# One chunk of the output projection's operands split in the stage before it, and four pairs of mLSTM roots taken as one pair

### What is the reference?

```python
def _layer(x, norm_g, w_in, w_out, ...):
    h = _rmsnorm(x, norm_g)
    proj = h @ w_in
    ...
    y_a = _merge(_swa_attention(q_a, k_a, v_a, sinks)) * jax.nn.silu(za)      # 384 columns
    h_m = _mlstm(...)
    h_m = _rmsnorm(h_m, mlstm_norm_g[:, None, :])                             # the "roots"
    y_b = _merge(h_m).astype(x.dtype) * jax.nn.sigmoid(om) * jax.nn.silu(zm)  # 384 columns
    y_c = _merge(_stick_breaking(...)).astype(x.dtype) * jax.nn.silu(zs)      # 256 columns
    y = jnp.concatenate([y_a, y_b, y_c], axis=-1)
    return x + y @ w_out
```

### What does the change do?

Four tiles `lead_w_hi`, `lead_w_lo` (128 x 1024) and `lead_y_hi`, `lead_y_lo` (128 x 512) are allocated in the stick stage. At its third unit from the end ScalarE writes the high part of y's chunk 0, at the next one the high part of the weights' chunk 0. VectorE writes both low parts after its last scan and ahead of the last `stick_y`. The projection takes these tiles as its chunk 0 and its loops on ScalarE and VectorE begin with chunk 1; the four semaphores of the splits now live across both stages. The weights' parts become one tile for each chunk in place of one tile for all. Apart from this, the four small tiles of the mLSTM norm become slices of one, and the roots are one logarithm and one exponential over all 16 columns, taken after the last sum. An unused tile of 48 columns sits ahead of the new ones.

```diff
+class LeadChunk:
+    def __init__(self, sb):
+        self.w_hi, self.w_lo = (sb(n, [P, D_MODEL], F32R) for n in ("lead_w_hi", "lead_w_lo"))
+        self.y_hi, self.y_lo = (sb(n, [P, OWN_TOKENS], F32R) for n in ("lead_y_hi", "lead_y_lo"))
...
-        m_small = [sb(f"m_small{j}", [P, 4, H]) for j in range(OWN)]
+        m_all = sb("m_small", [P, OWN, 4, H])
+        m_small = [m_all[:, j] for j in range(OWN)]
+        sb("unused", [P, 48])
+        lead = LeadChunk(sb)
...
-                def root(j):
-                    act.wait_ge(m_summed, j + 1)
-                    if j == 0:
-                        act.wait_ge(local_in, 3 * 16)
-                    nc.scalar.activation(m_small[j][:, RSTD, :], m_small[j][:, SS, :], ACT.Ln, scale=1.0 / D, bias=eps[:]).then_inc(rooted, 1)
-                    act.wait_ge(rooted, 2 * j + 1)
-                    nc.scalar.activation(m_small[j][:, RSTD, :], m_small[j][:, RSTD, :], ACT.Exp, scale=-0.5).then_inc(rooted, 1)
+                def roots():
+                    act.wait_ge(m_summed, OWN)
+                    act.wait_ge(local_in, 3 * 16)
+                    nc.scalar.activation(m_all[:, :, RSTD, :], m_all[:, :, SS, :], ACT.Ln, scale=1.0 / D, bias=eps[:]).then_inc(rooted, 1)
+                    act.wait_ge(rooted, 1)
+                    nc.scalar.activation(m_all[:, :, RSTD, :], m_all[:, :, RSTD, :], ACT.Exp, scale=-0.5).then_inc(rooted, 1)
...
                     take(u + 2)
+                    if u == UNITS - 3:
+                        act.wait_ge(wy_done, OWN)
+                        nc.scalar.activation(lead.y_hi[:], y[:, 0, :], ACT.Copy).then_inc(y_hi_done, 1)
+                    if u == UNITS - 2:
+                        act.wait_ge(w_out_in, 16 * W_EARLY)
+                        nc.scalar.activation(lead.w_hi[:], heads.weight_parts()[0], ACT.Copy).then_inc(w_hi_done, 1)
...
+                dve.wait_ge(y_hi_done, 1)
+                nc.vector.tensor_tensor(lead.y_lo[:], y[:, 0, :], lead.y_hi[:].bitcast(F32), ALU.subtract).then_inc(split, 1)
+                dve.wait_ge(w_hi_done, 1)
+                nc.vector.tensor_tensor(lead.w_lo[:], heads.weight_parts()[0], lead.w_hi[:].bitcast(F32), ALU.subtract).then_inc(w_done, 1)
                 stick_y(1)
...
-                for i, k in enumerate(ORDER):
+                for i, k in list(enumerate(ORDER))[1:]:
```

More of the change, by code:

```diff
@@ L1463, in load_heads, with stick_and_local @@
             queue.dma_start(dst[:], self.A[src].rearrange("(h d) t -> d h t", d=ML_DIM)).then_inc(self.head_in, 16)
-def stick_and_local(nc, A, own, cols, snap, inputs, heads, w_out_in):
+OUT_SEMS = ("y_hi_done", "w_hi_done", "split", "w_done")
+class LeadChunk:
+    def __init__(self, sb):
+        self.w_hi, self.w_lo = (sb(n, [P, D_MODEL], F32R) for n in ("lead_w_hi", "lead_w_lo"))
+        self.y_hi, self.y_lo = (sb(n, [P, OWN_TOKENS], F32R) for n in ("lead_y_hi", "lead_y_lo"))
+def stick_and_local(nc, A, own, cols, snap, inputs, heads, w_out_in, out_sems):
     H, D, E = ML_HEADS, ML_DIM, ML_DIM + 1
@@ L1502, in stick_and_local @@
     M_SUM = {11: 0, 16: 1, 19: 2, 22: 3}
-    M_ROOT = {22: (0, 1, 2, 3)}
+    M_ROOTS = 22
     M_NORM = {25: 0, 28: 1, 30: 2, 32: 3}
@@ L1526, in stick_and_local @@
         m_sq = sb("m_sq", [P, H, D])
-        m_small = [sb(f"m_small{j}", [P, 4, H]) for j in range(OWN)]
+        m_all = sb("m_small", [P, OWN, 4, H])
+        m_small = [m_all[:, j] for j in range(OWN)]
         MDEN, MRDEN, SS, RSTD = range(4)
+        sb("unused", [P, 48])
+        lead = LeadChunk(sb)
+        y_hi_done, w_hi_done, split, w_done = (out_sems[n] for n in OUT_SEMS)
         z_ps, t_ps, o_ps = ps("z_ps", [P, HALVES, W]), ps("t_ps", [P, HALVES, KEY_TILES, P]), ps("o_ps", [P, OWN_TOKENS])
@@ L1637, in _ @@
                             weigh_window(j)
-                        for j in M_ROOT.get(u, ()):
-                            root(j)
+                        if u == M_ROOTS:
+                            roots()
                         act.preload_act_table_set("sigmoid_and_others")
@@ L1850, in norm @@
                 def norm(j):
-                    dve.wait_ge(rooted, 2 * (j + 1))
+                    dve.wait_ge(rooted, 2)
                     nc.vector.tensor_tensor(h_sb[j][:], h_sb[j][:], m_small[j][:, RSTD, :].unsqueeze(2).to_broadcast([P, H, D]), ALU.mult).then_inc(normed, 1)
@@ L1910, in _, with project @@
                         stick_y(0)
+                dve.wait_ge(y_hi_done, 1)
+                nc.vector.tensor_tensor(lead.y_lo[:], y[:, 0, :], lead.y_hi[:].bitcast(F32), ALU.subtract).then_inc(split, 1)
+                dve.wait_ge(w_hi_done, 1)
+                nc.vector.tensor_tensor(lead.w_lo[:], heads.weight_parts()[0], lead.w_hi[:].bitcast(F32), ALU.subtract).then_inc(w_done, 1)
                 stick_y(1)
-def project(nc, A, own, w_raw, w_out_in):
+    return lead
+def project(nc, A, own, w_raw, w_out_in, lead, out_sems):
     HALVES, N = 2, 512
@@ L1923, in project @@
         w_raw = w_raw + [sb(f"w_raw{k}", [P, D_MODEL])[:] for k in range(len(w_raw), KC)]
-        w_hi, w_lo = (sb(n, [P, KC, D_MODEL], F32R) for n in ("w_hi", "w_lo"))
-        y_hi, y_lo = ([sb(f"{n}{b}", [P, OWN_TOKENS], F32R) for b in range(RING)] for n in ("y_hi", "y_lo"))
+        w_hi, w_lo = ([first[:]] + [sb(f"{n}{i}", [P, D_MODEL], F32R)[:] for i in range(1, KC)] for n, first in (("w_hi", lead.w_hi), ("w_lo", lead.w_lo)))
+        y_hi, y_lo = ([first] + [sb(f"{n}{b}", [P, OWN_TOKENS], F32R) for b in range(1, RING)] for n, first in (("y_hi", lead.y_hi), ("y_lo", lead.y_lo)))
         x = [sb(f"x{j}", [P, D_MODEL]) for j in range(OWN)]
         out_ps = ps("out_ps", [P, OWN, HALVES, N])
-        w_hi_done, w_done, y_hi_done, split, multiplied, added, stored = (sem(n) for n in (
-            "w_hi_done", "w_done", "y_hi_done", "split", "multiplied", "added", "stored"))
+        y_hi_done, w_hi_done, split, w_done = (out_sems[n] for n in OUT_SEMS)
+        multiplied, added, stored = (sem(n) for n in ("multiplied", "added", "stored"))
         w_in, x_in = [sem(f"w_in{b}") for b in range(2)], sem("x_in")
@@ L1956, in _ @@
                         act.wait_ge(w_in[part_of(i)], 3 * 16)
-                    nc.scalar.activation(w_hi[:, i, :], w_raw[i], ACT.Copy).then_inc(w_hi_done, 1)
+                    nc.scalar.activation(w_hi[i], w_raw[i], ACT.Copy).then_inc(w_hi_done, 1)
             @block.tensor
@@ L1962, in products @@
                     c, b = slice(half * N, (half + 1) * N), i % RING
-                    nc.tensor.matmul(out_ps[:, j, half, :], y_hi[b][:, qcols(j)], w_hi[:, i, c], start=(i == 0), stop=False)
-                    nc.tensor.matmul(out_ps[:, j, half, :], y_hi[b][:, qcols(j)], w_lo[:, i, c], start=False, stop=False)
-                    return nc.tensor.matmul(out_ps[:, j, half, :], y_lo[b][:, qcols(j)], w_hi[:, i, c], start=False, stop=(i == KC - 1))
+                    nc.tensor.matmul(out_ps[:, j, half, :], y_hi[b][:, qcols(j)], w_hi[i][:, c], start=(i == 0), stop=False)
+                    nc.tensor.matmul(out_ps[:, j, half, :], y_hi[b][:, qcols(j)], w_lo[i][:, c], start=False, stop=False)
+                    return nc.tensor.matmul(out_ps[:, j, half, :], y_lo[b][:, qcols(j)], w_hi[i][:, c], start=False, stop=(i == KC - 1))
                 def wait_split(i):
@@ L1996, in _ @@
                     dve.wait_ge(w_hi_done, i + 1)
-                    nc.vector.tensor_tensor(w_lo[:, i, :], w_raw[i], w_hi[:, i, :].bitcast(F32), ALU.subtract).then_inc(w_done, 1)
+                    nc.vector.tensor_tensor(w_lo[i], w_raw[i], w_hi[i].bitcast(F32), ALU.subtract).then_inc(w_done, 1)
                 for j in range(OWN):
@@ L2033, in build @@
         w_out_in = sem("w_out_in")
+        out_sems = {n: sem(n) for n in OUT_SEMS}
         with ExitStack() as first:
@@ L2046, in build @@
             inputs.allocate(nc, late, range(KEYS_AHEAD, KEY_RING))
-            stick_and_local(nc, A, own, cols, snap, inputs, heads, w_out_in)
-        project(nc, A, own, heads.weight_parts(), w_out_in)
+            lead = stick_and_local(nc, A, own, cols, snap, inputs, heads, w_out_in, out_sems)
+        project(nc, A, own, heads.weight_parts(), w_out_in, lead, out_sems)
 def ranges(*parts):
```

### What did one profiled run look like?

How to read it: one execution, slowest core, us unless ns; L and a number is a source line. 1 busy time by engine, 2 the same in 40 slices (tenths; PEclk the granted TensorE clock), 3 DMA queues, 4 the chain that set the end, 5 groups by cost and what they waited for, 6 DMA issues and landing times. The chain is left out here.

```text
span 894.9 us, 13641 instructions; the slowest of 8 cores (887.1 to 894.9 us)
## 1 busy us (share of the span) xinstructions
PE 847.9 (95%) x5598; PEld 749.8 (84%) x5598; DVE 488.9 (55%) x762; ACT 362.9 (41%) x546; POOL 56.6 (6%) x91
## 2 busy tenths in 40 slices
PE   5889998999999999999999799999998999989798
PEld 4789998899898998988989789898886777767586
DVE  3746655544564455635523362583334987978642
ACT  4444434333352433524311451422234674576430
POOL 1200000000000000000000000300000211000000
PEclk9989999899999999999999999999997999989899
DMA  6432431435142351333312631445664821410242
GB/s 203 131 117 73 130 117 61 127 118 184 65 142 104 118 182 65 130 115 118 119 60 90 214 100 49 156 157 205 222 213 109 257 72 37 93 62 2 69 167 94
DMA packets 68679, 108.43 MB, mean 121 GB/s; under 512 B 10309, under 2 KB 50250, under 8 KB 66698
## 3 DMA queue, kind: packets, MB, share of 16 engines
q1 hardware_dynamic: 68618, 107.57, 37.5%
HBM read 71.57 MB, written 32.57 MB: 116 GB/s over the span
## 5 line engine op out<-in xcount | busy, mean ns | idle before, releaser
L605 PE MATMUL a_tok_ps<-a_wt_hi,a_h_hi 128*128 128x264 f32 (+1 forms) x512 | 160.8, 314 | 3.8 <-POOL a_wt_lo L413 3.1
L607 PE MATMUL a_tok_ps<-a_wt_hi,a_h_lo 128*128 128x264 f32 (+1 forms) x512 | 159.4, 311 | 0.0
L606 PE MATMUL a_tok_ps<-a_wt_lo,a_h_hi 128*128 128x264 f32 (+1 forms) x512 | 159.3, 311 | 0.0
L591 PE MATMUL a_chan_ps<-a_h_hi,a_wc_hi 128*128 128x512 f32 (+1 forms) x400 | 143.9, 360 | 7.2 <-DVE a_h_lo L185 4.0
L593 PE MATMUL a_chan_ps<-a_h_hi,a_wc_lo 128*128 128x512 f32 (+1 forms) x400 | 140.8, 352 | 0.0
L592 PE MATMUL a_chan_ps<-a_h_lo,a_wc_hi 128*128 128x512 f32 (+1 forms) x400 | 140.6, 352 | 0.0
L605 PEld LDWEIGHTS a_tok_ps<-a_wt_hi,a_h_hi 128*128 128x128 f32 x512 | 97.4, 190 | 4.6 <-POOL a_wt_lo L413 3.5
L606 PEld LDWEIGHTS a_tok_ps<-a_wt_lo,a_h_hi 128*128 128x128 f32 x512 | 97.5, 190 | 0.3
L607 PEld LDWEIGHTS a_tok_ps<-a_wt_hi,a_h_lo 128*128 128x128 f32 x512 | 97.3, 190 | 0.0
L591 PEld LDWEIGHTS a_chan_ps<-a_h_hi,a_wc_hi 128*128 128x128 f32 x400 | 77.6, 194 | 17.8 <-DVE a_h_lo L185 4.2
L1890 DVE TENSOR_TENSOR_SCAN s_left<-s_stay,s_carry,s_zero 128x513 f32<-128x513 f32 x64 | 80.5, 1302 | 17.0 <-ACT s_stay L1586 17.0
(11 more groups left out here) (252 smaller groups left out, 1345.4 us busy)
## 6 DMA issues: line engine op xcount, KB each, us to landing
a_xt<-in_x_view SPq DMA_DIRECT2D x15, 1024.0 KB, 5.1
b_w_raw<-in_w_own SPq DMA_DIRECT2D x17, 512.0 KB, 5.4
tok<-a_tok SPq DMA_DIRECT2D x16, 388.0 KB, 3.4
km<-a_km_tok SPq DMA_DIRECT2D x16, 384.0 KB, 3.6
b_v<-tok SPq DMA_DIRECT2D x7, 776.0 KB, 6.8
b_km<-km SPq DMA_DIRECT2D x7, 768.0 KB, 5.4
i_keys<-ks SPq DMA_DIRECT2D x20, 256.0 KB, 4.0
ks<-a_ks_hi SPq DMA_DIRECT2D x16, 256.0 KB, 2.5
```

The costliest lines, as they stand in the source:

```text
L591: nc.tensor.matmul(out, wc_hi[:, i, k, :], hi, start=(k == 0), stop=False)
L605: nc.tensor.matmul(out, hi[:, k, t], wt_hi[half][:, k, :], start=(k == 0), stop=False)
L606: nc.tensor.matmul(out, hi[:, k, t], wt_lo[half][:, k, :], start=False, stop=False)
L607: mm = nc.tensor.matmul(out, lo[:, k, t], wt_hi[half][:, k, :], start=False, stop=(k == KC - 1))
```

### What were the times without the change?

| what | value |
|---|---|
| device time, median of 3 | 904.24 us (901.69 to 907.25) |
| the profiled execution's own time | 896.72 us |
| its span, slowest core (core 5) | 894.9 us |
| spans of the eight cores | 887.1 to 894.9 us |
| busy share of the span: PE, DVE, ACT, POOL | 95%, 55%, 41%, 6% |
| mean granted TensorE clock, core 5 | 0.971 |
| four pairs of roots (Ln, Exp) on ScalarE, core 5 | 782.73 to 784.53 us, a pair starts every 0.42 to 0.43 us |
| last transposes of the stick stage to the end of its last outputs, core 5 | 837.73 to 841.03 us |
| first matmul of the output projection, core 5 | 845.49 us |
| last residual addition, core 5 | starts at 891.79 us, 0.69 us long |

### Did it help?

The kernel now needs 0.82% less time.

| | before | changed |
|---|---|---|
| device time, median | 904.24 us (19 runs) | 897.3 us (19 runs) |
| ratio, changed to before | | 0.9918, 95% interval 0.9897 to 0.9939 |
| device time of the profiled execution | 896.72 us | 901.58 us |
| spans of the eight cores | 887.1 to 894.9 us | 879.5 to 899.7 us |

The time fell by 0.8%, about 7 us; 898.3 us was forecast. In a later comparison on another occasion the same two kernels had a ratio of 0.9955 (0.9939 to 0.9972), about 4 us, with medians of 899.3 and 895.3 us. Disturbed executions are left out of the ratios, but not of the medians.

What follows compares the result with a forecast made beforehand. Where the change acts, the kernel was taken as bound by chains, not an engine's total. The terms 3.0 + 2.6 - 1.0 + 1.3 = 5.9 us off 904.24 gave 898.3 us, range 893.5 to 902.5.

Steps and rivals of the forecast that it cites:

- The splits of chunk 0 fit into idle time: Stage change: splits use ScalarE waits of about 1 us and VectorE's 3.40 us, against 0.69 + 1.23 us of low parts.
- TensorE starts 3.0 us sooner: Stage change: TensorE, idle 4.46 us until 845.49, can start the projection at about 842.5, 3.0 us off the path.
- The pause is what halves the clock, worth 2.6 us: Projection's start: the first 12 matmuls took 5.2 us at 0.50; keeping full clock saves half, 2.6 us.
- A pause of 1.5 us ends before the clock falls: Stage change: the clock fell some 2.9 us into the old pause, so one of 1.5 us should end before that.
- 1.0 us is given back to the wait for chunk 2's weights: Projection: 48 matmuls end at 853.4, chunk 2's low part comes at 853.7, on core 1 2.0 us late; 1.0 us counted.
- The roots give 1.3 us, and nothing for the clock: mLSTM norm: three pairs of 0.42 us leave ScalarE where the scan waited 3.54 us; a later clock fall counted as nothing.

### Why was the prediction right, and where its terms were not?

The main cause of the measured gain, as shown: TensorE begins the output projection 0.47 us after the last product of the stick stage (VectorE's `stick_y`), not 3.28 us, because its first operands are split into high and low parts in idle time before. That is 2.8 us off the path of every core. With the shorter pause the clock mostly stays up; together they brought the stretch from the last product to the last addition from 49.9 us (mean of eight cores) to 46.6 and 46.2 us in two profiled executions. The other part is the roots of the mLSTM's norm. With these alone taken as one pair the kernel took 0.9965 of its time, 3.1 us less; with the early split alone also 0.9965. In stretches on the mean core the whole is 1.3 us of the roots themselves, 1.2 us of clock behind them and 3.5 us at the projection, 6.0 us of 904.24. The time of the whole kernel fell by 0.8% (0.6 to 1.0%) in one comparison and by 0.45% (0.3 to 0.6%) in another.

Point by point:

- *The splits of chunk 0 fit into idle time.* Right. The stretch from the last scan to the last product was 4.53 us before and 4.54 after.
- *TensorE starts 3.0 us sooner.* Right, 2.8 us: the next stage still needs 0.47 us to open and issue.
- *The pause is what halves the clock, worth 2.6 us.* Right in its mechanism, a little too large. With the old pause filled with matmuls that nothing reads, all eight cores ran the projection at 1.00 and took 44.5 us from its first real matmul. Before it was 47.0 us on core 5, from which the 2.6 us had been read, and 46.6 on the mean core. That is 2.5 and 2.1 us. On two cores, where the half clock was shorter, it was 46.1 us.
- *A pause of 1.5 us ends before the clock falls.* Only mostly. In four profiles with a pause of 1.65 us, 5 of 32 core passes (one core in one profiled execution) had the half clock at the start and lost 1.6 us.
- *1.0 us is given back to the wait for chunk 2's weights.* This is the term that was mis-sized where it counts. In the second profile of the changed kernel it was 0.9 us on the mean core, but 3.9 us on the slowest: 2.07 us of waiting, and the half clock behind that pause. The prediction had read 2.0 us of waiting for one core and put nothing for the clock behind it. With each chunk's arrival waited for by itself, and not three at a time, the wait vanished on all cores, and six of eight took 45.0 us where the slowest core had taken 48.9. In the first profile almost nothing went to this wait (0.49 us on one core). There a granted clock of 0.81 on six cores took 1.4 us on the mean core, and the prediction had no term for that.
- *The roots give 1.3 us, and nothing for the clock.* The direct part was 1.26 us. The clock was put at nothing, and that was wrong: with the roots taken as one pair, TensorE's pause behind them was 1.19 us in place of 2.44. The half clock followed it in 12 of 40 core passes in place of 21 of 24, and the mean from there to the end of the last scan was 49.0 us in place of 50.2.

So two errors of about 1 us each stood against each other on the mean core. For the projection 3.0 + 2.6 - 1.0 = 4.6 us had been counted and about 3.5 measured; for the roots 1.3 counted and 2.5 measured. That the sum of 5.9 us comes so near the 6.0 us of the stretches is in part luck. So is the nearness of 898.3 us to the measured 897.3: the two comparisons differ by about 3 us, more than either error.

What stays open: why one comparison gave 7 us and another 4. The median of the kernel before lay 4.9 us lower in the second, that of the changed kernel 2.0 us. In the 16 executions of the changed kernel behind the first ratio the mean granted clock was 0.968 on cores 0 to 3 and 0.978 on cores 4 to 7; in the 10 of the second it was 0.979 on both. The profile of the first occasion had 0.81 on cores 0 to 3, which fits. What the kernel before was granted on that occasion is not on record, so the share of this clock in the difference is not shown.

### What carries over to other kernels?

Read a pause of TensorE at a stage change twice: once for its length, once for the clock of the matmuls behind it. When the pause is taken out, ask at once for the next operand that was hidden by the slow start; here it was a transfer that had been given time by the pause itself, and the largest loss fell on the slowest core. Where small operations on another engine stand in the chain between two busy stretches of TensorE, merging them can be worth about twice their own time (here 2.5 us for 1.26).

### What did the runs show of the hardware that was not expected?

- The half clock goes with the length of TensorE's pause, but not strictly. Ahead of the projection, after 4.46 us, all 16 core passes had it; after 1.65 us, 5 of 32; after 0.63 us or less, none of 16. Inside the projection, where TensorE stood for weights, six pauses of 0.5 to 1.3 us didn't bring it, and the two of 2.07 and 2.30 us did. Behind the roots, between stretches with gaps of their own, 1.19 us brought it in 12 of 40 and 2.44 us in 21 of 24.
- Beside 1.00 (2.4 GHz) and 0.50 (1.2 GHz) there is a granted clock of 0.81, on neither of the two levels. It came in two of eight profiled executions: in the first of the changed kernel on cores 0 to 3, from about 166 us on, off and on, and on cores 6 and 7 in the projection; and on cores 6 and 7 in the changed kernel with a wait for each weight chunk, where matmuls came every 0.26 us in place of 0.227 and the stretch from the last product to the last addition took 5.7 and 6.1 us longer. It always had both cores of a pair (0 and 1, 2 and 3, or 6 and 7). The Trainium skill, TensorE: Matmul & The Clock Gate, Part 1, tells of a peak-current limiter that takes a whole die to 13/16 of the clock, 1.95 GHz, once three of its cores run dense matmuls. The level agrees with the 0.81. The extent doesn't: on cores 4 to 7 two of four had it while the others were never granted it, in both executions, and in six executions all cores ran these matmuls side by side without it.
- A float32 matmul of 128 columns and 128 rows stands in the trace as two records and took 0.22 us (22 in 4.91 us), twice the 0.11 us from one transpose of the same size to the next.
- The first of six transfers asked for together can be used long before the third: waited for by itself, chunk 2 was split 5.8 to 8.5 us after the projection's first matmul (16 core passes); waited for with two others, 8.4 to 13.3 us after it (24).
